# Serial chain steps moved into the rotating banks, gating values, low-rank, norm and score products cut to 64 columns, queries in two pairs of banks

### What is the reference?

```python
proj = rmsnorm(x, g_pre_mix) @ w_in                  # r, k, v, ranks; gu, gv; q; gates
# branch a, a linear recurrence for each of 16 heads of width 64:
S = S * w_t[:, :, None, :] + sa[..., None] * bv_t[:, :, None, :] + v_t[..., None] * k_t[:, :, None, :]
y_t = einsum('bhvk,bhk->bhv', S, r_t)                # then a norm over each head, a bonus and a gate
# with w_t and a from low-rank products: tanh(xw) @ w_decay, xa @ w_aaa, and kk normalised by head
# branch b: u = gelu(gu); v = layernorm(gelu(gv)); out = u * (tril(w_s) @ v + b_s)
# branch c: attention of q over mem @ w_mem_k, mem @ w_mem_v, computed as (q @ w_mem_k.T) @ mem.T
gates = sigmoid(gt)
mix = sum(gates * einsum('btnw,nwd->btnd', branches, w_branch)) @ w_out
h = x + rmsnorm(mix, g_post_mix)
y = h + rmsnorm((gelu(gate) * val) @ w_down, g_post_ffn)   # gate, val = conv(rmsnorm(h) @ w_up)
```

### What does the change do?

The seven late steps become ordinary steps of the ring of three banks, each at the head of its group, and VectorE signals them as it does the others. The two low-rank products (z, za) are issued as four 64x64 quadrants in two banks; the products of the gating values, of the norm of kk and of the scores are cut into 64-column halves. The groups are nine instead of ten, the gate step and the transposed tiles (vT, kaT) stand at other places, and the exponentials of ScalarE stand one group later. The gating values run in the middle of the query projection. The products of queries and keys use two pairs of banks, and their turns stand behind later products. The diff, cut to its core:

```diff
@@ -87,28 +87,31 @@
 
-SEGMENTS = [(("A", "B", "beT"), "S1", 3), (("A2", "B2", "Bk"), "S2", 2), (("RT1", "B4", "Cb"), "S3", 2), ((), None, 1),
-            (("RT2", "gate", "Ck"), "X", 2), (("Q", "QT", "Z0"), "y", 2), (("Q2", "QT2", "Z1"), "mean", 2),
-            (("QT4", "Z2", "bonus"), "var", 2), (("Z3", "XB"), None, 2), (("G", "S0"), None, 1.5)]
+TAKEN_BY |= {name: "d" for name in ("S1", "S2", "S3", "X", "y", "mean", "var")}
+
+SEGMENTS = [(("A", "B", "beT"), "S1", 2.5), (("A2", "B2", "Bk"), "S2", 2), (("RT1", "B4", "Cb"), "S3", 2), (("RT2", "Ck"), "X", 2),
+            (("Q", "QT", "Z0"), "y", 2), (("Q2", "QT2", "Z1"), "mean", 2), (("QT4", "Z2", "bonus"), "var", 2), (("Z3", "XB"), None, 2),
+            (("G", "S0"), None, 2)]
 TAIL = [t for _, t, _ in SEGMENTS if t]
 
-PREPARE_AFTER = [["k_in", "v_in"], [], ["kk"], ["z", "za", "ssq"], ["logs"], ["key"], ["norm_a"], ["norm_b", "norm"], ["alpha", "ops"],
-                 ["rest"]]
-
-TURN_AFTER = [[], [("alT", 0), ("alT", 1)], [], [], [], [("vT", 0), ("vT", 1)], [("kaT", 0), ("kaT", 1)], [], [], []]
+PREPARE_AFTER = [["k_in", "v_in"], [], ["kk"], ["z", "za", "ssq"], ["logs"], ["exps", "key"], ["norm_a"], ["norm_b", "norm"],
+                 ["alpha", "ops", "rest"]]
+
+TURN_AFTER = [[], [("alT", 0), ("alT", 1)], [], [("kaT", 0), ("kaT", 1)], [("vT", 0)], [("vT", 1)], [], [], []]
 RING_BANKS = (4, 5, 6)
 NZ = sum(ZW)
+QUERY_BANKS = ((2, 0), (3, 1), (2, 0), (3, 1))
 T_R, T_GU, T_Q, T_GV, T_GATE, N_OWN = 0, 1, 2, 3, 4, 10
 
-    return {"frame": 0.9, "own": 1.75 if e[1] == T_GV else 0.88, "query_w": 0.88, "score": 0.9, "qk_turn": 0.4, "branch": 0.88}.get(e[0], 0)
+    return {"frame": 0.9, "own": 2.6 if e[:2] == ("own", T_GV) else 0.88, "query_w": 0.88, "score": 0.9, "qk_turn": 0.4, "branch": 0.88}.get(e[0], 0)
 
...
@@ -236,14 +239,14 @@
     feed(4)
-    prepare(["ssq", "logs", "key", "norm_a", "norm_b", "norm", "alpha"], 0)
+    prepare(["ssq", "logs", "exps", "key", "norm_a", "norm_b", "norm", "alpha"], 0)
     feed(KD - 4)
     extra = {(2, 0): [("q_turn",)], (2, 2): [("gv_mean",)], (2, 6): [("gv_squares",)], (3, 0): [("gv_var",)],
-             (3, 1): [("gv_gain", 0)], (3, 2): [("gv_gain", 1)], (3, 6): [("gating",)], (3, 8): [("b_turn",)]}
+             (3, 1): [("gv_gain", 0)], (3, 2): [("gv_gain", 1)], (3, 5): [("gating",)], (3, 7): [("b_turn",)]}
     after = {(3, 0): [("gv_root",)], (6, 0): [("mem_root",)]}
...
@@ -252,17 +255,17 @@
     query, gating, tiles = own(T_Q), branch(1, 0), {t: own(t) for t in range(T_GATE, N_OWN)}
-    share = {0: [(gate_in, 99), (query, 8)], 1: [(query, 99), (own(T_GV), 99)], 2: [(tiles[4], 99), (tiles[5], 8)],
+    share = {0: [(gate_in, 99), (query, 8)], 1: [(query, 4), (own(T_GV), 99), (query, 99)], 2: [(tiles[4], 99), (tiles[5], 8)],
              3: [(tiles[5], 99), (tiles[6], 99)], 4: [(tiles[7], 99), (tiles[8], 8)], 5: [(tiles[8], 99), (tiles[9], 99)]}
     def query_part(i):
+
         for n, e in enumerate(query_keys(*divmod(i, 2))):
             stream.append(e)
-            if n == 1 and turns:
-                stream.append(turns.pop())
-        turns.append(("qk_turn", *divmod(i, 2), 1))
-        stream.append(("qk_turn", *divmod(i, 2), 0))
+            if n in (1, 3) and turns:
+                stream.append(turns.pop(0))
+        turns.extend([("qk_turn", *divmod(i, 2), b) for b in range(2)])
 
...
@@ -278,19 +281,23 @@
                 stream.append(("score", *divmod(i, KD // 2)))
-                if i == 1:
-                    stream.append(turns.pop())
+                if i in (1, 3):
+                    stream.append(turns.pop(0))
         tail = 9 if j == KW - 1 else 0
         for n, (names, late, w) in enumerate(SEGMENTS):
+            if j and late:
+                step(late, j - 1)
             for name in names:
                 step(name, j)
-            if j and late:
-                events.append(("tail", late, j - 1))
+            if n == 6 and j < KW - 1:
+                step("gate", j)
+            if j == KW - 2 and n == len(SEGMENTS) - 1:
+                step("gate", KW - 1)
             if j and late == "var":
                 events.append(("heads_root", j - 1))
-            if j and n == 8:
+            if j and n == 7:
                 events.append(("heads_out", j - 1))
...
@@ -719,15 +723,16 @@
                 p = j % 2
-                n = None if name in TAIL else RING[name, j][0]
-                o = bank[7] if name in TAIL else ring_bank(name, j)
-                if name in TAIL:
-                    turn_free(pe, ("tail", name, j))
-
-                elif n < 2:
+                if name == "za":
+                    return
+                n = RING[name, j][0]
+                o = ring_bank(name, j)
+
+                if n < 2:
                     pe.wait_ge(S("frame_out"), 4)
-                if name not in TAIL and n >= 3:
-                    taken(pe, *next(key for key, v in RING.items() if v[0] == n - 3))
+                if n >= 3:
+                    for m in (n - 3, n - 2) if name == "z" else (n - 3,):
+                        taken(pe, *next(key for key, v in RING.items() if v[0] == m))
 
...
@@ -763,16 +768,13 @@
                          "X": ["S3"], "y": ["X", "Z3", "Ck"], "mean": ["y"], "var": ["mean"]}.get(name, [])
-                for m in needs:
-                    if m in TAIL:
-                        taken(pe, m, j)
                 for by in "da":
 
-                    pe.wait_ge(S("turned"), 2 * (3 * j + {"G": 1, "XB": 2, "S0": 3}[name]))
+                    pe.wait_ge(S("turned"), 2 * (3 * j + {"G": 1, "XB": 3, "S0": 3}[name]))
                 if name == "A":
...
@@ -847,15 +849,21 @@
                     ins = head_sums(o[:, 0:SL], ysq)
-                elif name in ("z", "za"):
-                    r = slice(0, 64) if name == "z" else slice(64, 128)
+                elif name == "z":
+
                     pe.wait_ge(S("wa_ready"), 2)
                     pe.wait_ge(S("small_in"), 48)
-                    ins = pe.matmul(o[:, 0:NF], w_low[r, 128 * j:128 * j + 128], wa_in[r, 0:NF], start=True, stop=True)
+                    for h in range(2):
+                        for m, n in enumerate(("z", "za")):
+                            r, c = slice(64 * m, 64 * m + 64), slice(64 * h, 64 * h + 64)
+                            ins = pe.matmul(ring_bank(n, j)[c, 0:NF], w_low[r, 128 * j + 64 * h:128 * j + 64 * h + 64], wa_in[r, 0:NF],
+                                            start=True, stop=True)
+                            if h and n == "z":
+                                ins.then_inc(S("ring_ps"), 1)
                 elif name == "ssq":
                     pe.wait_ge(S("kk_sq"), j + 1)
-                    ins = pe.matmul(o[:, 0:NF], head_ones, sq[:, 0:NF], start=True, stop=True)
-                ins.then_inc(S("turn_ps" if name in TAIL else "ring_ps"), 1)
+                    ins = head_sums(o[:, 0:NF], sq[:, 0:NF])
+                ins.then_inc(S("ring_ps"), 1)
 
...
@@ -866,7 +874,7 @@
                     if k == 0 and t >= 2:
-                        pe.wait_ge(S("own_out"), t - 1)
+                        pe.wait_ge(S("own_out"), 4 if t == T_GATE else t - 1)
                     if k == 0 and t == T_GV:
...
@@ -874,7 +882,10 @@
                         for h in range(2):
-                            ins = pe.matmul(bank[2 + h][:, :], x_t[:, k, A0:OFF], w[:, 512 * h:512 * h + 512], start=k == 0, stop=k == KD - 1)
+                            for g in range(2):
+                                a = A0 + 64 * g
+                                ins = pe.matmul(bank[2 + h][64 * g:64 * g + 64, :], x_t[:, k, a:a + 64], w[:, 512 * h:512 * h + 512],
+                                                start=k == 0, stop=k == KD - 1)
                     last_of(e, u, ins)
...
@@ -910,7 +921,7 @@
                 elif kind == "q_turn":
-                    pe.wait_ge(S("own_out"), T_Q + 1)
+                    pe.wait_ge(S("own_out"), T_GV + 1)
                     turn4(e, stage[:, 1, :])
...
@@ -942,15 +953,20 @@
                     _, r, c, d, b, u = e
+                    part = 2 * r + c
                     if d == 0 and b == 0:
-                        if r + c == 0:
-                            turn_taken(pe, ("q_turn",))
+                        turn_taken(pe, ("q_turn",))
+                        if part == 0:
                             pe.wait_ge(S("frame_out"), 2 * (KW + 1))
+                            pe.wait_ge(S("own_out"), N_OWN - 1)
+                        elif part == 1:
+                            pe.wait_ge(S("own_out"), N_OWN)
+                            pe.wait_ge(S("branch_out"), 2)
                         else:
-                            pe.wait_ge(S("query_w_out"), 4 * r + 2 * c)
+                            pe.wait_ge(S("query_w_out"), 2 * part - 2)
                     w = weights(u)
                     for h in range(2):
```

(47 more changed lines are left out.)

### Where does the old version spend its time?

How to read it: one execution, slowest core, us unless ns; L and a number is a source line. 1 busy time by engine, 2 the same in 40 slices (tenths; PEclk the granted TensorE clock), 3 DMA queues, 4 the chain that set the end, 5 groups by cost and what they waited for, 6 DMA issues and landing times.

```text
span 1087.0 us, 18217 instructions; the slowest of 8 cores (1080.9 to 1087.0 us)
## 1 busy us (share of the span) xinstructions
PE 894.2 (82%) x7764; PEld 423.7 (39%) x7764; DVE 374.4 (34%) x914; ACT 192.4 (18%) x392; POOL 37.9 (3%) x76
## 2 busy tenths in 40 slices
PE   4999999899999999997999974876966666666665
PEld 3634644555546565654755421221611111111111
DVE  5643622446654465775632101111110110111013
ACT  3122202214122424233221002110000000000001
POOL 0000100000000000000000100000000000000010
PEclk9999999999989999998999997899999999999999
DMA  9999894269694969595779999999999999999996
GB/s 262 336 342 334 291 305 166 96 223 315 204 330 165 323 228 320 213 320 181 251 234 330 318 346 347 343 328 344 342 324 347 346 332 339 344 337 330 345 339 231
DMA packets 48432, 319.24 MB, mean 294 GB/s; under 512 B 6640, under 2 KB 8976, under 8 KB 11104
## 3 DMA queue, kind: packets, MB, share of 16 engines
q1 hardware_dynamic: 44448, 305.90, 83.5%
q0 software_dynamic: 3904, 12.17, 3.5%
HBM read 316.68 MB, written 1.37 MB: 293 GB/s over the span
## 4 chain that ended last, share of the span: by engine, by line
PE 54%; DMA 40%; DVE 3%; issue 1%; ACT 1%; SPq 1%; DVEq 0%; ACTq 0%
PE bank L692 19%; DMA weight_ring<-in_w_up 15%; PE bank L708 11%; DMA weight_ring<-in_w_down 10%; PE bank L895 6%; PE bank L903 5%; DMA small<-in_w_up 3%; DMA ends_and_queries<-in_w_down 3%; DMA rows_and_state<-in_w_out 3%; DMA small<-in_w_down 3%; PE bank L877 3%; DMA weight_ring<-in_w_own 2%; PE bank L700 1%; PE bank L1013 1%; PE bank L991 1%; PE bank L969 1%
## 5 line engine op out<-in xcount | busy, mean ns | idle before, releaser
L692 PE MATMUL bank<-weight_ring,x_and_work 128*64 128x512 f32 x1312 | 313.1, 607 | 79.6 <-DMA weight_ring<-in_w_up 37.1
L692 PEld LDWEIGHTS bank<-weight_ring,x_and_work 128*64 128x64 f32 x1312 | 85.1, 137 | 271.3 <-issue 156.3
L1308 DVE TENSOR_SCALAR x_and_work<-x_and_work,consts 128x16 f32<-128x16 f32 x11 | 2.6, 236 | 325.9 <-ACT x_and_work L1097 325.9
L895 PE MATMUL bank<-x_and_work,weight_ring 128*64 128x266 f32 x576 | 94.7, 407 | 18.2 <-DMA weight_ring<-in_w_frame 13.9
L1094 ACT ACTIVATE x_and_work<-bank 128x256 f32<-128x256 f32 (+3 forms) x96 | 42.5, 443 | 362.2 <-PE bank L708 154.0
L708 PEld LDWEIGHTS bank<-x_and_work 64*64 64x64 f32 x2240 | 74.8, 136 | 34.9 <-issue 31.6
L708 PE MATMUL bank<-x_and_work 64*64 64x64 f32 x2240 | 85.9, 222 | 0.0
L903 PE MATMUL bank<-x_and_work,weight_ring 128*64 128x266 f32 x512 | 81.8, 393 | 0.0
L1490 DVE STREAM_TRANSPOSE x_and_work<-x_and_work 32x160 f32<-32x160 f32 (+1 forms) x192 | 62.4, 325 | 6.6
L895 PEld LDWEIGHTS bank<-x_and_work,weight_ring 128*64 128x64 f32 x576 | 39.8, 142 | 40.8 <-issue 21.6
L1304 DVE TENSOR_TENSOR x_and_work<-x_and_work 128x320 f32<-128x320 f32 (+3 forms) x98 | 51.9, 529 | 10.8 <-ACT x_and_work L1288 7.8
(11 more groups left out here) (276 smaller groups left out, 832.5 us busy)
## 6 DMA issues: line engine op xcount, KB each, us to landing
weight_ring<-in_w_own SPq DMA_DIRECT2D x80, 1024.0 KB, 13.0
weight_ring<-in_w_up SPq DMA_DIRECT2D x49, 1024.0 KB, 33.1
weight_ring<-in_w_down SPq DMA_DIRECT2D x27, 1024.0 KB, 33.8
weight_ring<-in_w_branch SPq DMA_DIRECT2D x21, 1024.0 KB, 12.8
weight_ring<-in_w_frame SPq DMA_DIRECT2D x18, 1024.0 KB, 12.9
weight_ring<-in_w_query SPq DMA_DIRECT2D x8, 1024.0 KB, 8.1
weight_ring<-in_w_out SPq DMA_DIRECT2D x8, 1024.0 KB, 28.8
w_ranks<-in_w_up SPq DMA_DIRECT2D x7, 1024.0 KB, 33.9
```

Of the source, the lines that this page charges most:

```text
L692: ins = pe.matmul(out[64 * h:64 * h + 64, :], x, w[:, 512 * h:512 * h + 512], start=start, stop=stop)
L895: pe.matmul(b[0][r, 0:NF], w[:, r], x_t[:, k, 0:NF], start=k == 0, stop=k == KD - 1)
```

### How fast was the old version?

| stretch, us | TensorE busy, us | granted clock | DMA share | GB/s |
|---|---|---|---|---|
| 180 to 200 | 18.15 | 1.00 | 0.38 | 134 |
| 200 to 220 | 18.24 | 0.91 | 0.29 | 105 |
| 320 to 340 | 20.00 | 0.76 | 0.68 | 256 |
| 460 to 480 | 20.00 | 1.00 | 0.96 | 296 |
| 480 to 500 | 14.45 | 0.84 | 0.63 | 231 |
| 500 to 520 | 18.21 | 0.99 | 0.57 | 190 |
| 540 to 560 | 19.50 | 1.00 | 0.49 | 161 |
| 560 to 600 | 40.00 | 1.00 | 1.00 | 328 |

### What was predicted before the run?

The prediction took TensorE's instruction stream to bound the kernel until about 560 us, and the transfers from there on. With 25 us saved and 9 us coming back, net 16 us, it forecast 1075 us, between 1063 and 1088.

### Faster or slower?

Run time went down by 1.1%.

The changed kernel takes 1079.84 us (median, 1079.09 to 1104.77); timed beside it, the kernel before takes 1095.09 us. The ratio is 0.9885, with a 95% interval of 0.9861 to 0.9909: 1.1% faster. The two medians alone would give 0.986, the lower end of that interval; the kernel before ran between 1089.94 and 1095.91 us. Some executions run in a slower state, with a lower granted clock on one die (the 1104.77 us is one), and the ratios leave these out. The profiled execution took 1079.53 us.

What follows compares the result with a forecast made beforehand.

Steps and rivals of the forecast that it cites:

- 25 us saved: Forecast total of time that goes from TensorE's stage: 4 + 8 + 3.6 + 5 + 3 + 1.6 us.
- 9 us paid: Forecast cost in the three-bank ring: one in six of 56 serial steps meets a wait of 1 us.
- The query waits: Query turns wait 8.1 us for ScalarE's copies; two pairs of banks and later turns were to cover nearly all.
- The frame's wait of 3.6 us: Wait of the frame behind the gating values, forecast to be covered whole, saving 3.6 us.
- the cover: Query products moved behind the gating values were to cover the frame's wait there, 3.6 us.
- The gating values: Gating-value steps: three 64-column pairs replace a pair and two 128-column products, 0.23 us less, times 16: about 4 us.
- The serial steps in the ring: Seven serial steps per round enter the three-bank ring; their new waits were to give 9 us back.
- waits in the shared bank: Products in the shared bank wait for VectorE's serial steps; some 5 us were to go when those steps leave.
- The low-rank and score terms: Low-rank quadrants side by side: 3 us saved over seven rounds; score products: about 0.1 us in each of 16 events.
- The bound: Until about 560 us TensorE's instruction stream bounds, then transfers; time saved ahead of 560 us should reach the end nearly whole.

### Why the time was forecast nearly right, and for which of the reasons

The forecast was 1075 us, from 25 us saved and 9 us paid; 1079.84 us were measured, against 1095.09 for the kernel before beside it, ratio 0.9885 (0.9861 to 0.9909). By the ratio some 12 us were saved, where 16 were forecast. The main cause is one that the sum did not hold: **the new order of the events**. Put into the kernel before by itself (nine groups, preparation, gate step, exponentials and transposed tiles at their new places, no other part of the change), it gives 0.9896 (0.9877 to 0.9915). The changed kernel, with all the other parts, stands 0.1% below that, less than the intervals can tell. In the stage up to the last product of the queries with the memory rows the new order alone took TensorE's idle time from 21.8 to 14.1 us and its busy time from 470.6 to 467.4; with all the other parts the busy time fell by another 7.5 us and 6.2 us of idle time came back. So what they save and what they cost nearly cancel, and that the forecast came near is in part luck. The other parts as a whole were not run in the old order.

**The order was taken for a means and given no term.** It works in layers. Nine groups instead of ten, with the next round prepared one group later against the chain, took 0.4% off (0.9959, 0.9943 to 0.9975): round 1 fell from 63.5 to 59.7 us and the stretch behind round 7's low-rank products from 83.5 to 79.9. With the gate step and ScalarE's exponentials moved too the ratio was 0.9918 (0.9892 to 0.9945); in the traces the difference lies in rounds 3 to 7, 220.4 against 224.3 us. On the four cores that kept the full clock with nine groups alone it was 220.4 against 222.0, so more than half of it is TensorE's clock behind the gating. With the transposed tiles moved as well the last stretch fell from 79.6 to 76.3 us. The gate step and the exponentials were not separated, the intervals of the last two layers overlap, and why nine groups shorten the stage was not shown.

**The tiles measure nothing alone and carry the whole gain in the changed kernel.** Moved alone in the kernel before they gave 0.9990 (0.9973 to 1.0007). Put back alone in the changed kernel they cost the whole gain: 0.9999 (0.9983 to 1.0015). The trace of that run shows why: VectorE turned a whole tile for 2.93 us ahead of the 0.22 us step that frees a bank of the ring, and TensorE's waits for that line rose from 1.2 us in one to 9.6 us in six. The kernel before with the serial steps in the ring alone, whose tiles stand whole as well, has six such waits too, 10.0 us; in the kernel before, with the steps in the shared bank, TensorE waited 1.3 us for that step, in two. Rounds 3 to 7 took 231.8 us instead of 219.9 with the tiles put back; on the three cores that kept the full clock they took 227.4, so 7.5 us go with the tiles and the rest, on the other five, with the clock from round 4 to 5. So a move that looks like tidying paid for another that costs.

**The query waits: read rightly, put down to the wrong cause, and worth less than their length.** The forecast put 8.1 us of waits for ScalarE's copies down to the single pair of banks, with turns that stood too early. With these two put back in the changed kernel only 0.08% was lost (0.9893, 0.9862 to 0.9923), and the waits were 3.1 us in four, none above 0.9. With the new order alone, still on one pair of banks, the longest wait fell from 5.5 to 2.3 us. With the new order but for the tiles it stayed at 5.1, 7.3 us in all, and the kernel was still 0.8% faster, so the gain does not hang on this wait. In the kernel before the copies stood in ScalarE's queue behind the root of a head norm, the root behind a step of VectorE, and that step behind its transposes: ScalarE idled 4.57 us ahead of the root's table load, and the copies at 493.81 us began as the root ended. "Perfetto Trace Analysis" of the Trainium skill, in Per-instruction lifecycle, Tensor Engine Instruction, has ScalarE and VectorE as strict FIFO; the trace agrees, with ready copies that stood behind that 4.57 us wait. The wait was read by its releaser's name and not followed to what held the releaser.

**The frame's wait of 3.6 us changed its name.** The forecast had it covered by query products that move behind the gating values. It is gone from the changed kernel, but a wait of 2.6 us stands at the gate step, which meets ScalarE while it is busy with the same gating values. With the old gating values put back the 3.6 us stayed away and the 2.6 us stayed. In the kernel before with nine groups alone the frame still waited 2.2 us; with gate step and exponentials moved too the frame's wait was gone and the 2.6 us stood at the gate step. The step of the forecast that failed is the cover: the wait went with the gate step and the exponentials and not with the query products, and what went was about 1 us.

**The gating values were forecast well.** 4 us were expected from 0.23 us at each of 16 steps. A step between others of its kind went from 2.92 to 2.58 us in the chain; six of the 16 stand behind other products and gained only about 0.19 us or less, some 4.5 us in all. With this part alone put back the kernel lost 0.39%, 4.3 us, with intervals that just touch. The pair between the gating values fell from 1.01 us to the 0.86 us that pairs have in an unbroken run. "TensorEngine Tiling (Array Packing)" of the Trainium skill, in Tiling Modes, Key Properties, says that a change of the tiling mode drains TensorE; the 0.15 us at a pair that stood between 128-column products agrees with it, and so do the pairs of the changed kernel behind 64x64 products, which still take 1.01 us.

**The serial steps in the ring cost what was said, and the waits that they leave were no gain.** 9 us were to come back against 5 us of waits in the shared bank, so 4 us net. Moved alone in the kernel before they cost 0.31% (1.0031, 1.0012 to 1.0049), 3.4 us. The sizes inside were rougher: six waits for VectorE came to 10.0 us, some up to 3.1 us long, where nine of 1 us were assumed, so that the net came out is partly luck. In the changed kernel rounds 3 to 7 are no longer than before (219.9 and 220.8 us), since the whole tiles no longer stand ahead of those steps.

**The low-rank and score terms were too large.** 3 us were to come from low-rank products side by side in quadrants. The two products overlapped already: both took 0.65 us together in the trace of before, not 0.44 each in turn. With the norm's product a round took 1.29 us, then 1.06, plus a new wait of 0.50 us for a second free bank. The changed kernel with these products alone back at 128 columns gave 0.9915 (0.9883 to 0.9946), whose interval overlaps that of the change; its stage ended 2.0 us later, so the worth of the part is open. Score products were to lose 1.6 us and their busy time fell from 17.0 to 16.5.

**The bound was right.** The last product of the queries with the memory rows ends 10.3 us earlier in the median of the cores (538.7 after 549.0), TensorE's last transposition some 8 us earlier, and the transfers are at full share sooner. Savings ahead of 560 us did reach the end.

### What carries over to other kernels?

Follow a wait through its releaser: the engine named may itself have stood behind another engine's side work, and then more banks don't help while a move of that side work does. In a kernel whose engines walk one list, treat every move of an event as a term of the sum, and ask above all what stands on an in-order engine ahead of the short step that frees a bank. Test parts both ways, alone in the kernel before and undone in the kernel after, since here one part measured nothing in the one and the whole gain in the other.

### What did the runs show of the hardware?

Behind the gating, TensorE's granted clock can fall on some cores of an execution and not on others. In the profiled execution of before only core 5 fell; its window and core 0's (same columns as the windows above):

```profile
320.00:330.00 10.00, 10.00 (x42) 5.00 (x42) 2.54 (x8) 0.00 (x0) 0.58 (x1) 0.52 0.63 221
```

```profile
320.00:330.00 10.00, 10.00 (x111) 6.46 (x112) 4.62 (x12) 1.93 (x3) 0.58 (x1) 1.00 0.93 299
```

At 0.52, close to the lower level of 1.2 GHz, core 5 issued 42 matmul instructions in the time in which core 0 issued 111, in part of other shapes. The same gating product on core 5 and on core 0:

```profile
320.18 0.69 PE L931 MATMUL bank<-mem_region,scratch 128*64 128x128 f32 x2
```

```profile
320.40 0.43 PE L931 MATMUL bank<-mem_region,scratch 128*64 128x128 f32 x2
```

The fall made rounds 4 to 5 last 65.5 us on core 5 and 61.0 on the others, and core 5 ended as the slowest core of that execution. Ahead of the fall TensorE ran the gating's small products with a wait of 0.87 us for VectorE; core 0 ran the same products with the same wait and did not fall, so what sets a fall off stays open. Behind the gating none of the cores fell in the changed kernel's profiled execution; five did with the tiles put back, four with the nine groups alone, and two with the tiles alone moved.

The clock is not the main cause of the gain. Over the executions that the ratios count, timed together on one chip, the mean granted clock of all cores was 0.9617 in the kernel before, 0.9648 with the new order alone and 0.9608 in the changed kernel with the tiles put back. The 0.0031 between the first two is 0.3%; by an estimate that lets the whole time follow the clock it is 3.5 us at most, of the 11 us gained.

A change of ScalarE's function table took 1.28 us each time, and the function behind it began at once (load at 492.23 us, root at 493.52). "ScalarE activation tables: per-element evaluation and per-set limits" of the Trainium skill, in What a function is on this engine, has 1283 ns for one load; the trace agrees.
